# Five chunk products of the second block's mixer as seven block products each

### Which function is being tuned?

```python
proj = hn @ w_in
q_pre, f_pre, i_pre, og_pre, lx, ly, ga, gb = jnp.split(proj, idx, axis=-1)
o_a = hgrn2_branch(q_pre, f_pre, i_pre, og_pre, lb, hg_norm_g)
o_b = rglru_branch(lx, ly, conv_w, conv_b, w_r, b_r, w_i, b_i, lam)
merged = jax.nn.sigmoid(ga) * (o_a @ w_up_a) + jax.nn.sigmoid(gb) * (o_b @ w_up_b)
return merged @ w_out
```

### Which lines change?

Three of the four gate chunks (all but the first half of `ga`) and the second up product, in two column halves, become five units. A unit is a 2 by 2 block product: seven products of half-size blocks stand in for eight. VectorE makes four sums of activation blocks once for the gates and once for the up product, and four sums of weight blocks for every unit; ScalarE copies the first product out of PSUM; VectorE adds the seven results up. The sums lie in buffers that are free at that time, one of them the slot of the first expert load, whose start therefore waits for the last unit. The gates' sigmoid moves behind the result sums, the up result is written first and then gated, and the output projection waits for it in blocks of four channel groups and 128 tokens.

```diff
-    + unit_tiles(4, 11) + [("ua", 4), ("ub", 4), ("wo2", 4),
+    + unit_tiles(4, 5) + [(("u7", c), 4) for c in range(3)] + [("ua", 4), (("u7", 3), 4), (("u7", 4), 4), ("wo2", 4),
...
+UNIT_ORDER = ("p1", "p2", "p6", "p7", "p4", "p5", "p3")
...
-    for i in range(2, UNITS // 2):
-        cols(3072 + 512 * i, TILE["unit", 2 * i + 1])
+    cols(3072 + 512 * 2, TILE["unit", 5])
+    for i in range(3):
+        cols(3072 + 512 * (3 + i), TILE["u7", i] + 2)
     rows(out, d["w_up_a_2"][0], 4, TILE["ua"] + 3)
     v = d["w_up_b_2"][0].rearrange("(k p) n -> p k n", p=P)
-    out.append(([(0, 4, D, v[:, 0:4, :])], ("used",)))
-    out.append(([(0, 4, D, v[:, 4:8, :])], ("full", TILE["ub"] + 3)))
+    out.append(([(0, 4, D, v[:, 0:4, :])], ("full", TILE["u7", 4] + 1)))
+    out.append(([(0, 4, D, v[:, 4:8, :])], ("full", TILE["u7", 4] + 2)))
...
+        unit_xsum = [flat(v)[:, 0:2048].rearrange("p (s k n) -> p s k n", s=4, k=4) for v in (lx, xc)]
+        unit_wsum = [[v.rearrange("p (m k n) -> p m k n", m=2, k=4) for v in buffers] for buffers in (
+            (spare[:, 2048:3072], spare[:, 3072:4096], flat(og), xn[:, 1, :]),
+            (spare[:, 0:1024], spare[:, 1024:2048], xn[:, 0, :], hmeta[:, :]))]
+        unit_p1 = [mflat[:, 1024:1280], mflat[:, 1280:1536], mflat[:, 1024:1280], flat(iu)[:, 0:256], flat(iu)[:, 256:512]]
+        unit_us = [v.rearrange("p (s m n) -> p s m n", s=3, m=2) for v in (mflat[:, 1536:2304], flat(iu)[:, 512:1280])]
...
+        def unit_blocks(c, first):
+
+            if c < 3:
+                return lambda i, l: slot(first + c, KD, 512)[:, 4 * l:4 * l + 4, 256 * i:256 * i + 256].rearrange("p k (m n) -> p m k n", m=2)
+            o = 512 * (c - 3)
+            return lambda i, l: slot(first + 4 + l, 4, D)[:, :, o + 256 * i:o + 256 * i + 256].rearrange("p k (m n) -> p m k n", m=2)
+
+        def unit_x(c):
+
+            src = xT if c < 3 else th
+            return lambda l, j: src[:, 4 * l:4 * l + 4, NM + P * j:NM + P * j + P]
+
+        UNIT_AT = N_LOADS - 8
...
-            sp.wait_ge(sem("lru_ready"), 1)
+            sp.wait_ge(psum_full(TILE["u7", 4] + 3), fills(TILE["u7", 4] + 3))
...
-            for u in range(4, UNITS):
+            for u in range(4, 6):
                 unit_out(u)
             ch += UNITS // 2 + 1
+
+            def unit_seven(c, *names):
+
+                w, x, xs = unit_blocks(c, UNIT_AT), unit_x(c), unit_xsum[c // 3]
+                ws = unit_wsum[c % 2]
+                for name in names:
+                    if name in ("p6", "p7", "p4"):
+                        pe.wait_ge(sem("unit_sums"), n.next("unit_sums"))
+                    if name == "p6" and c % 3 == 0:
+                        pe.wait_ge(sem("unit_xsums"), n.next("unit_xsums"))
+                    lhs, rhs = dict(p1=(w(0, 0), x(0, 0)), p2=(w(0, 1), x(1, 0)), p3=(ws[3], x(1, 1)), p4=(w(1, 1), xs[:, 3]),
+                                    p5=(ws[0], xs[:, 0]), p6=(ws[1], xs[:, 1]), p7=(ws[2], xs[:, 2]))[name]
+                    at = UNIT_ORDER.index(name)
+                    tile = TILE["u7", c] + at // 2
+                    b = claim(tile) if at % 2 == 0 else psum[tile % NPS]
+                    o = 256 * (at % 2)
+                    for m in range(2):
+                        for k in range(4):
+                            ins = mm(b[:, o + P * m:o + P * m + P], lhs[:, m, k, :], rhs[:, k, :], start=(k == 0), stop=(k == 3))
+                    if at % 2 or at == 6:
+                        ins.then_inc(psum_full(tile), 1)
+                return ins
+
+            for c in range(3):
+                pe.wait_ge(chunk_full(UNIT_AT + c), full_at[UNIT_AT + c])
+                unit_seven(c, *UNIT_ORDER)
...
-                for m in range(KD):
-                    tile = TILE["ub"] + m // 2
-                    b = claim(tile) if part == 0 and m % 2 == 0 else psum[tile % NPS]
-                    o = 256 * (m % 2)
-                    for k in range(4):
-                        ins = mm(b[:, o:o + 256], slot(ch + part, 4, D)[:, k, P * m:P * m + P], th[:, 4 * part + k, NM:NTOK],
-                                 start=(part == 0 and m % 2 == 0 and k == 0), stop=(part == 1 and k == 3), skip_group_check=True)
-                    if part and m % 2:
-                        ins.then_inc(psum_full(tile), 1)
-                if part == 0:
-                    ins.then_inc(sem("chunks_used"), 1)
+            unit_seven(3, *UNIT_ORDER)
+            unit_seven(4, *UNIT_ORDER)
...
-                if k % 2 == 0:
+                if k == 0:
                     pe.wait_ge(sem("merged_ready"), n.next("merged_ready"))
+                if k == 4:
+                    pe.wait_ge(sem("merged_ready"), n.next("merged_ready", 2))
                 out_rows(0, k)
+            pe.wait_ge(sem("merged_ready"), n.next("merged_ready"))
...
-            for u in range(5, UNITS):
-                copy_unit(u)
+            copy_unit(5)
+
+            def unit_p1_copy(c):
+
+                tile = TILE["u7", c]
+                act.wait_ge(psum_full(tile), fills(tile))
+                act.activation(unit_p1[c], psum[tile % NPS][:, 0:256], ACT.Copy).then_inc(sem("unit_p1_copied"), 1)
+
+            def unit_sigmoid(c):
+
+                dst = (ga[:, 4:8, :], gb[:, 0:4, :], gb[:, 4:8, :])[c]
+                act.wait_ge(sem("unit_ready"), n.next("unit_ready"))
+                act.activation(dst, dst, ACT.Sigmoid).then_inc(sem("unit_gates"), 1)
+
+            unit_p1_copy(0)
+            unit_p1_copy(1)
+            for c in range(3):
+                unit_sigmoid(c)
+                unit_p1_copy(2 + c)
...
+            def unit_x_sums(i):
+
+                x, xs = unit_x(3 * i), unit_xsum[i]
+                TT(xs[:, 0], x(0, 1), x(0, 0), ALU.subtract).then_inc(sem("dve_step"), 1)
+                step()
+                TT(xs[:, 1], x(1, 1), xs[:, 0], ALU.subtract).then_inc(sem("dve_step"), 1)
+                step()
+                TT(xs[:, 2], x(1, 1), x(0, 1), ALU.subtract).then_inc(sem("dve_step"), 1)
+                TT(xs[:, 3], x(1, 0), xs[:, 1], ALU.subtract).then_inc(sem("unit_xsums"), 1)
+                v.wait_ge(sem("dve_step"), n.next("dve_step"))
+
+            def unit_w_sums(c):
+
+                w, ws = unit_blocks(c, UNIT_AT), unit_wsum[c % 2]
+                for ch in ((UNIT_AT + c,) if c < 3 else (UNIT_AT + 4, UNIT_AT + 5)):
+                    v.wait_ge(chunk_full(ch), full_at[ch])
+                TT(ws[0], w(1, 0), w(1, 1), ALU.add).then_inc(sem("dve_step"), 1)
+                step()
+                TT(ws[1], ws[0], w(0, 0), ALU.subtract).then_inc(sem("unit_sums"), 1)
+                TT(ws[2], w(0, 0), w(1, 0), ALU.subtract).then_inc(sem("unit_sums"), 1)
+                v.wait_ge(sem("unit_sums"), n.next("unit_sums", 2))
+                TT(ws[3], w(0, 1), ws[1], ALU.subtract).then_inc(sem("unit_sums"), 1)
+                n.next("unit_sums")
+
+            def unit_results(c, dst, ready):
+
+                tile = TILE["u7", c]
+                part = lambda i: bank(tile + i // 2)[:, 256 * (i % 2):256 * (i % 2) + 256].rearrange("p (m n) -> p m n", m=2)
+                p1, p2, p6, p7, p4, p5, p3 = [part(i) for i in range(7)]
+                p1 = unit_p1[c].rearrange("p (m n) -> p m n", m=2)
+                u2, u3, u4 = [unit_us[c // 3][:, i] for i in range(3)]
+                c11, c12, c21, c22 = [dst[:, 2 * i:2 * i + 2, P * j:P * j + P] for i in range(2) for j in range(2)]
+                v.wait_ge(sem("unit_p1_copied"), c + 1)
+                TT(c11, p1, p2, ALU.add).then_inc(psum_free(tile), 1)
+                v.wait_ge(psum_full(tile + 1), fills(tile + 1))
+                TT(u2, p1, p6, ALU.add).then_inc(sem("dve_step"), 1)
+                step()
+                TT(u3, u2, p7, ALU.add).then_inc(sem("dve_step"), 1)
+                step()
+                v.wait_ge(psum_full(tile + 2), fills(tile + 2))
+                TT(c21, u3, p4, ALU.add).then_inc(sem("dve_step"), 1)
+                step()
+                v.wait_ge(psum_free(tile), fills(tile))
+                ready(0)
+                TT(u4, u2, p5, ALU.add).then_inc(psum_free(tile + 2), 1)
+                v.wait_ge(psum_free(tile + 2), fills(tile + 2))
+                TT(c22, u4, p7, ALU.add).then_inc(psum_free(tile + 1), 1)
+                v.wait_ge(psum_full(tile + 3), fills(tile + 3))
+                TT(c12, u4, p3, ALU.add).then_inc(psum_free(tile + 3), 1)
+                for i in (1, 3):
+                    v.wait_ge(psum_free(tile + i), fills(tile + i))
+                ready(1)
+
+            def unit_done(j):
+
+                if j:
+                    v.sem_inc(sem("unit_ready"), 1)
+
+            unit_x_sums(0)
             for u in range(4):
                 v.wait_ge(psum_free(TILE["unit", u]), fills(TILE["unit", u]))
             TT(gel, ly, ly, ALU.mult).then_inc(sem("dve_step"), 1)
@@ -2610,31 +2729,45 @@
             v.wait_ge(sem("dve_step"), n.next("dve_step"))
```

(39 more changed lines are left out.)

### What does the profiler show before the change?

How to read it: one execution, slowest core, us unless ns; L and a number is a source line. 1 busy time by engine, 2 the same in 40 slices (tenths; PEclk the granted TensorE clock), 3 DMA queues, 4 the chain that set the end, 5 groups by cost and what they waited for, 6 DMA issues and landing times.

```text
span 1648.5 us, 19403 instructions
## 1 busy us (share of the span) xinstructions
PE 1619.4 (98%) x8224; PEld 1041.9 (63%) x8224; DVE 870.9 (53%) x1512; ACT 191.2 (12%) x308; POOL 61.4 (4%) x93
## 2 busy tenths in 40 slices
PE   7999999999999999999999999999999999999997
PEld 3865489974458655999545867887544444444442
DVE  4796676764659875766647666701531212222122
ACT  1321000000114110000002430500100000000000
POOL 2001030000010010010000000000000000000000
PEclk9999999999999999999999999999999999999999
DMA  5632565452543325455534332447699999999994
GB/s 172 214 121 87 168 168 168 153 204 102 206 141 132 127 93 171 153 181 162 196 144 162 132 113 89 157 152 297 247 427 429 425 428 428 426 428 427 428 427 204
DMA packets 116527, 374.60 MB, mean 227 GB/s; under 512 B 9892, under 2 KB 57608, under 8 KB 104408
## 3 DMA queue, kind: packets, MB, share of 16 engines
q1 hardware_dynamic: 112736, 370.36, 59.0%
q0 software_dynamic: 1232, 2.22, 0.7%
q10 hardware_dynamic: 2472, 0.77, 0.2%
HBM read 372.28 MB, written 1.05 MB: 226 GB/s over the span
## 4 chain that ended last, share of the span: by engine, by line
PE 95%; DMA 3%; DVE 1%; ACTq 0%; issue 0%; POOLq 0%; POOL 0%; SPq 0%; DVEq 0%
PE bank L726 15%; PE bank L987 15%; PE bank L1373 13%; PE bank L657 10%; PE bank L1425 6%; PE bank L669 6%; PE bank L1196 5%; PE bank L1350 3%; PE bank L1379 3%; DMA arena<-in_w_up 2%; PE bank L1118 2%; PE bank L970 2%; PE bank L1248 2%; PE bank L1128 2%; PE bank L1262 2%; PE bank L677 2%
## 5 line engine op out<-in xcount | busy, mean ns | idle before, releaser
L1373 PE MATMUL bank<-arena,mix 128*64 128x512 f32 x640 | 167.8, 592 | 1.8 <-DMA arena<-in_w_up 1.8
L657 PE MATMUL bank<-weights,xT 128*128 128x512 f32 x384 | 167.9, 594 | 0.5 <-DVE xT L1741 0.4
L726 PE MATMUL bank<-arena 128*128 128x512 f32 x296 | 133.2, 592 | 0.0
L657 PEld LDWEIGHTS bank<-weights,xT 128*128 128x128 f32 x384 | 72.4, 191 | 86.7 <-issue 86.6
L2780 DVE TENSOR_TENSOR mix<-mix,bank 128x512 f32<-128x512 f32 x16 | 16.9, 1055 | 207.3 <-PE bank L1373 207.3
L1373 PEld LDWEIGHTS bank<-arena,mix 128*64 128x64 f32 x640 | 54.6, 137 | 110.9 <-issue 110.9
L1373 PE MATMUL bank<-weights,mix 128*64 128x512 f32 x384 | 112.0, 592 | 0.0
L987 PE MATMUL bank<-arena 128*128 128x128 f32 x960 | 110.5, 275 | 0.0
L987 PEld LDWEIGHTS bank<-arena 128*128 128x128 f32 x960 | 108.8, 192 | 0.0
L726 PEld LDWEIGHTS bank<-arena 128*128 128x128 f32 x296 | 56.0, 190 | 69.9 <-issue 67.9
L669 PE MATMUL bank<-xT,weights 128*128 128x256 f32 x448 | 98.7, 380 | 0.1
(11 more groups left out here) (467 smaller groups left out, 2200.5 us busy)
## 6 DMA issues: line engine op xcount, KB each, us to landing
weights<-in_w_in SPq DMA_DIRECT2D x30, 2048.0 KB, 8.1
arena<-in_w_gate SPq DMA_DIRECT2D x20, 2048.0 KB, 16.9
arena<-in_w_up SPq DMA_DIRECT2D x20, 2048.0 KB, 18.7
arena<-in_w_down SPq DMA_DIRECT2D x20, 2048.0 KB, 21.9
weights<-in_w_gate SPq DMA_DIRECT2D x12, 2048.0 KB, 16.1
weights<-in_w_up SPq DMA_DIRECT2D x12, 2048.0 KB, 19.8
weights<-in_w_ffn_gate SPq DMA_DIRECT2D x22, 1024.0 KB, 5.5
weights<-in_w_ffn_up SPq DMA_DIRECT2D x22, 1024.0 KB, 8.0
```

The costliest lines, as they stand in the source:

```text
L657: ins = mm(b[:, :], xT[:, k, t0 + P * t:t0 + P * t + P], w[:, k, :], start=(k == 0), stop=(k == KD - 1))
L726: ins = mm(b[:, :], lhs[:, j, :], rhs[:, j, :], start=(first and j == 0), stop=(last and j == pairs - 1))
L1373: ins = mm(moe_bank[bank][SL * e:SL * e + SL, :], xsE[:, k, SL * e:SL * e + SL], w[e][:, k, :], start=(k == 0), stop=(k == KD - 1), skip_g ...
```

### What were the times without the change?

| what | before |
| --- | --- |
| median of the runs | 1650.58 us |
| the profiled execution, its own time | 1650.18 us |
| its span in the trace | 1648.5 us |
| PE busy over the span | 1619.4 us (98%) |
| VectorE busy over the span | 870.9 us (53%) |
| chain of waits: gates L1196, 8 units from 1041.79 | 55.25 us |
| chain: first up product L1236, from 1097.05 | 13.81 us |
| chain: second up product L1248, from 1110.86 | 27.63 us |
| chain: output projection L1262, from 1138.49 | 15.45 us to the first transposes |
| DMA share, 1140 to 1160, 1160 to 1180, 1180 to 1200, 1200 to 1600 | 0.95 to 1.02, 0.75, 0.46, 1.01 |
| granted TensorE clock, mean of the core | 0.998 |

### What did the forecast say?

TensorE was taken to bound the stage: 69.5 us out against 64.5 in gains 5.0, less some 0.5 for boundaries. The forecast was 1646.2 us, between 1644.8 and 1649.2.

### What happened to the run time?

New time over old: 0.996, so close to no change.

The kernel after the change took 1644.29 us (median, 1643.01 to 1645.33), the kernel before 1650.54 in the same comparison: a ratio of 0.996, 95% interval 0.995 to 0.9969.

A forecast was written before the change was run, and what follows sets the result against it.

The forecast's parts named there:

- the price of a narrow record: In the five units: 0.115 us a record, from the first block's gate and up products, 110.5 us over 960 records.
- boundaries: In the stage of the gates and second up product: some 0.5 us taken off the gain of 5.0.
- The units' term: TensorE time put in: five units of seven products, 112 records each, costing 64.5 us.
- the old form: TensorE time taken out: three gate chunks at 13.9 us each and the second up product at 27.8, together 69.5 us.
- the eighth shrinks because the narrow matmul pays for its weight load: In the five units: weight loads are busy almost as long as the matmuls, 108.8 against 110.5 us in the first block.
- VectorE would deliver in time: In the five units: about 24 us of weight sums and some 20 of result sums, first sum ready at about 1057.6.
- The forecast's slower side: Each of five units waits 2 us for VectorE or its chunk, giving 1655.5 us; chance of slower 0.08.
- the expert loads move up too: At the experts: loads restart when the first expert's gate matmuls free a slot, behind a DMA gap, so they move up.

### Why was the prediction right in its mechanism and wrong in its size?

The main cause of the measured 6.25 us: TensorE sets the time here, and it runs seven block products in place of eight. The three gate chunks and the second up product took 69.07 us before and 62.53 after, 6.54 less; 0.34 of that is missing at the end because the stretch began that much later, and what follows it took as long as before (510.0 us to the end in both traces). With the eighth product put back in the new form the kernel took 1652.38 us, 2 us slower than before the change, so the form itself gives nothing.

**The step that failed: the price of a narrow record.** It was taken from the first block's group of the same form: 110.5 us busy for 960 records, 0.115 us each, so that five units of 112 records would cost 64.5 us against 69.5 before; 0.5 more was held back for boundaries, for which no row was named, and 4.4 us were forecast. A record took 0.1117 us (62.53 / 560), the same as in an unbroken run, so no boundary cost anything. The units' term was 2.0 us too large and the boundaries' 0.5; the old form, priced in the same way, was 0.4 too large and made up for a little of it, and 5.0 less 0.5 is 4.5 and not 4.4. Together that is about the way from 4.4 to 6.5. The range left 1.4 us for a larger gain (1646.2 to 1644.8), less than these misses came to, and the measured 1644.29 lies below it.

**Why the row misled.** A group's busy time is the union of its own records, and every run of records counts to the modelled end of its last one, while the next run, in another group, has begun. TensorE's timeline of the kernel after shows it:

```profile
1055.78 3.73 PE L1269 MATMUL bank<-xT,weights 128*128 128x128 f32 x32
1059.35 3.74 PE L1269 MATMUL bank<-arena 128*128 128x128 f32 x32
1062.93 1.95 PE L1269 MATMUL bank<-arena,weights 128*128 128x128 f32 x16
```

The first 32 records are busy for 3.73 us, but the next start 3.57 us after them: 0.1116 us a record and not 0.1166. The shorter the runs, the more is counted twice: 16 records show 1.95 us. The right figure stood in the trace before the change, in its chain of waits over 300 to 340 us, where the first block's products of this form run unbroken:

```profile
299.90 40.20 PE bank L987 x360
```

40.20 / 360 is 0.1117 us. With it, and with 69.07 us for the old form from the same chain, the sum comes to 6.5 us.

**That the eighth shrinks because the narrow matmul pays for its weight load.** It shrinks as said; that the load is the reason is supported and not proven. Per 128 columns the wide records took 0.1079 us (27.63 / 128 is 0.2159 for 256 columns), the narrow ones 0.1117, 3.5% more; 7/8 times 1.035 is 0.906, and 69.07 times that is 62.5. With every record of the units cut to 64 columns the pace stayed at 0.1116 us and the kernel took 1707.15 us, so at that width the columns do not set the pace.

At 128 columns the 0.0038 us have two parts. The output projection's records of 512 columns took 0.4292 us (15.45 / 36), and a straight line through 512 and 256 columns gives an estimate of 0.1092 for 128. The 0.0013 from 0.1079 to there is, by that line, a fixed part of a record, which the wide form pays half as often; the other 0.0025 lie above the line. The trace of the kernel before has records of 128 columns that lie on the line, 16 transposes, and their load records are shorter, 141 ns where those of the products last 192:

```profile
425.35 1.91 PE L677 MATMUL bank<-ident,h 128*128 128x128 f32 x16
427.10 1.88 PE L710 MATMUL bank<-weights,arena 128*128 128x512 f32 x4
```
```profile
L677 PEld LDWEIGHTS bank<-ident,h 128*128 128x128 f32 x32 | 3.6, 141 | 1.1 <-issue 1.1
```

From 425.35 to 427.10 is 1.75 us, 0.1094 a record. A transpose differs from a product in more than its load, so this speaks for the load as the second part and does not settle it. The Trainium skill ("TensorE: Matmul & The Clock Gate", section "LDWEIGHTS (loading the stationary operand)") gives a load, in nanoseconds, as the stationary columns over 1.2, which for 128 columns makes an estimate of 106.7 ns; the pace of 111.6 ns measured at 64 columns lies 5 ns above that.

**That VectorE would deliver in time.** Right, with little to spare at one place. Its work grew by 43 us (870.9 to 914.2 busy) against the some 44 forecast. The first unit's sum was ready at 1058.4, TensorE came to it at about 1059.4, and the trace shows no wait. The forecast's slower side, five units waiting 2 us each for VectorE or for their weights, did not occur. With each weight sum done twice TensorE did wait, 8.95 us in all, and the kernel took 1655.49 us.

**That the expert loads move up too.** Right. The stage of the experts is as long as before, with the same 1.8 us of waiting for the last weights, although the first expert load now starts after the last unit, at 1132.32 where it was 1125.12. The gap in the loads ahead of the first expert took that up: 36 to 40 us after the output projection's start the DMA share is 1.03 where it was 0.20, and 44 to 48 us after it, it is 0.02 in both.

### What carries over to other kernels?

Take the cost of a stream of matmuls from start to start, over an unbroken run on the chain, and not from a group's busy time over its count: with runs of 16 to 32 records the latter was 3 to 7% too high here, and a gain that is a small difference of two such sums was off by 2 us in 6. When an operation is split to save arithmetic, price the narrower form first: here seven products at 128 columns kept 6.5 of the 8.6 us that an eighth of 69.07 would be, and with every record cut to 64 columns the kernel took 1707.15 us, far more than before the change. Sums moved to an idle engine are free only up to the slack of the tightest one, which was about 1 us for the first unit.

### What did the runs show of the hardware that was not expected?

A float32 record of 64 moving columns took as long as one of 128 (0.1116 and 0.1117 us, start to start, with a load of 128 columns each); one of 256 took 0.2159 and one of 512 took 0.4292. The trace of the kernel before shows it too: 32 records of 64 columns in a row took 3.52 us (133.40 to 136.92), 0.110 each.

Equal work just before the first expert ran at different clocks in kernels that differ elsewhere: TensorE, after short waits for the routing on VectorE, did 16 records in 3.39 us at a granted clock of 0.65 over 4 us with the whole change, and in 2.05 us at 1.00 with only the three gate chunks in seven products and the second up product plain. A wait of 6.04 us in the stage of the gates, with the weight sums doubled, was followed by 32 records in 5.72 us instead of 3.57. In the profiled executions the first of these made a difference of 1.6 us between two builds, a quarter of the gain studied here.
